# Gate chain and row sums moved between a mixer's projections, and the recurrence rewritten with one product per head and chunk in its chain

## The edit

The mixer's stages S_PREP and S_GATES go, and S_UW is joined to S_SCAN; their work is put elsewhere.

- **Order of the groups.** The 16-column group comes first (only its 16 columns are loaded), with the weights as the stationary operand: 24 products into 16 rows of one bank. Then the six channel groups, then fox_v. The loops over the groups are written out. Between the groups stand: after group 1 the small rows turned to columns (4 small products); after group 3 the cumulative sums (4 products); after group 4 one product that turns g and c to rows. PE waits after each until ACT has stored the result.
- **Gate chain.** DVE and ACT make it between the convolution's tiles and the copies of raw.
- **Row sums.** The squares are split too (ACT the high part, DVE square and low part), and PE sums them during group 7, three items behind each chunk, each in two single-pass products. The logarithm and exponentials are made in two parts, and the spread of each row is one single-pass product that sums both parts.
- **g and c over the partitions** both come from DRAM, in four transfers each of 128 columns.
- **Recurrence.** v_new is no longer made. With M_n = diag(exp(g_last)) - k_dec^T w per chunk, state_(n+1) = M_n state_n + k_dec^T u; M_n for all chunks ahead of the chain (DVE adds the diagonal). Outputs are u x (qk) plus state x (q_dec - w^T qk), for 128 tokens at a time. States 1 to 7 are kept in tmp; ACT and DVE store half of each.

Core of the diff:

```diff
+                weight_group(0, 1, small_product, small_done, x_chunk=lambda c: XP_MIX + c + 1)
+                mix_group(1)
+                small_to_columns()
+                pe.wait_ge(small_stored, 1)
+                mix_group(2)
+                mix_group(3)
+                cumulative_sums()
+                pe.wait_ge(cols_ready, 1)
+                mix_group(4)
+                sums_to_rows()
+                pe.wait_ge(rows_stored, 1)
+                mix_group(5)
+                mix_group(6)
+                mix_group(7, after_chunk=qk_row_sums)
+                pe.wait_ge(rs_ready, 1)
+                for i in range(N_QK):
+                    if i >= 4:
+                        pe.wait_ge(normed, i - 3)
+                    lhsT = sel_r[0:NROW2, i:i + 1].to_broadcast([NROW2, P]) if i < 8 else sel_pairs[0:NROW2, i - 8, :]
+                    mm(PS[:, 4 + i % 4, :], lhsT, rs_parts[0:NROW2, :], start=True, stop=True).then_inc(bc_done, 1)
...
+                def qk_row_sum(i):
...
+                    pe.wait_ge(sq_hi_ready, i + 1)
+                    mm(PS[0:NROW2, 4, :], lhsT, sq_hi[:, i % 2, :], start=i == 0, stop=False)
+                    pe.wait_ge(sq_ready, i + 1)
+                    mm(PS[0:NROW2, 4, :], lhsT, sq_lo[:, i % 2, :], start=False, stop=i == N_QK - 1).then_inc(ss_done, 1)
```

ACT's order around the groups (split_early and split_late are the chunks 0 to 3 and 4 to 7 of a group's weights):

```diff
+                split_late(3)
+                split_early(4)
+                raw_store(3)
+                sums_store()
+                split_late(4)
+                split_early(5)
+                rows_store()
+                raw_store(4)
...
+                split_early(7)
+                raw_store(6)
+                fn(raw[:, 12:16, 3:RW], raw[:, 12:16, 3:RW], ACT.Silu)
+                conv_silu(2)
+                act.drain()
+                i = 0
+                for c in LATE:
+                    while i < 3 * (c - DC // 2) + 2:
+                        qk_square(i)
+                        i += 1
+                    split_w(l, (MIX_GROUPS - 1) // 2, (MIX_GROUPS - 1) % 2, [c])
+                for i in range(i, N_QK):
+                    qk_square(i)
...
+                for t in range(NT):
+                    act.dma_start(gb[:, :, t * P:(t + 1) * P],
+                                  grow_dram[t * GH:(t + 1) * GH, :].rearrange("(o h) n -> o h n", o=1).to_broadcast([P, GH, P])).then_inc(gb_loaded, 16)
```

DVE's items of the row sums, and the recurrence on PE:

```diff
+                    v.tensor_tensor(sq_f[:, i % 2, :], x_i, x_i, ALU.mult)
+                    dve.drain()
+                    dve.wait_ge(sq_hi_ready, i + 1)
+                    v.tensor_tensor(sq_lo[:, i % 2, :], sq_f[:, i % 2, :], sq_hi[:, i % 2, :].bitcast(f32), ALU.subtract).then_inc(sq_ready, 1)
...
+                def step_products(t):
...
+                            last = mm(PS[:, 4 + n % 2, hs], w_neg[chunk_rows(n), t, hs], kd[chunk_rows(n), t, hs], start=True, stop=True)
...
+                        last = mm(PS[:, 6, hs], w_neg[:, t, hs], qk_t[:, t, hs], start=True, stop=True)
+                def next_state(n):
...
+                        last = mm(PS[:, b + h // 2, cols], kd[chunk_rows(n), t, hs], u_tok[chunk_rows(n), t, hs], start=h % 2 == 0, stop=n == 0 and h % 2 == 1)
...
+                        last = mm(PS[:, b + h // 2, cols], advance[:, n, hs], tmp[:, n, hs], start=False, stop=h % 2 == 1)
+                def outputs(t, hs_list):
...
+                        mm(PS[:, 7, hs], u_tok[:, t, hs], qk_t[:, t, hs], start=True, stop=False)
...
+                                last = mm(PS[:, 7, cols], tmp[:, n, hs], qd[:, h, n * CH:(n + 1) * CH], start=False, stop=n % 2 == 1)
+                for t in range(3):
+                    uw_products(t)
+                step_products(0)
+                uw_products(3)
+                next_state(0)
+                step_products(1)
+                next_state(1)
+                outputs(0, (0, 1))
+                step_products(2)
+                next_state(2)
+                outputs(0, (2, 3))
...
+                next_state(6)
+                outputs(2, (2, 3))
+                outputs(3, (0, 1, 2, 3))
```

More of the change, by code:

```diff
@@ L453, in parts_product, with weight_group @@
                 return mm(bank_ap, a_lo, b_hi, start=False, stop=final)
[L455 removed]
+            def weight_group(chunk0, tiles, product, done, free=None, x_chunk=None, after_chunk=None):
                 for c in range(DC):
@@ L543, in _, with small_product @@
-                last.then_inc(cums_done, 1)
-                pe.wait_ge(cums_stored, 1)
-                for h in range(GH):
-                    bank = 5 + h % 3
-                    if h >= 3:
-                        pe.wait_ge(gb_stored, h - 2)
-                    mm(PS[:, bank, :], sel(h, GH), row_T[0:GH, :], start=True, stop=True).then_inc(gb_done, 1)
-                stage_end(pe, l, S_GATES)
+                def small_product(c, m):
+                    return parts_product(PS[0:16, 7, :], w_hi[:, c % WCHUNKS, 0:16], w_lo[:, c % WCHUNKS, 0:16],
+                                         x_hi[:, c, :], x_lo[:, c, :], c == 0, c == DC - 1)
@@ new lines, in mix_group, with small_to_columns @@
+                def mix_group(p, after_chunk=None):
+                    i0, b0 = 4 * (p - 1), 4 * ((p - 1) % 2)
+                    product = token_tile(0, (x_hi, x_lo), 512) if p == MIX_GROUPS - 1 else channel_tile(b0, (x_hi, x_lo), SEQ)
+                    weight_group(DC * p, 4, product, proj_done, free=lambda m: (raw_stored, i0 + m + 1), after_chunk=after_chunk)
+                def small_to_columns():
+                    pe.wait_ge(small_rows_stored, 1)
+                    for t in range(NT):
+                        last = mm(PS[:, 7, t * 16:(t + 1) * 16], small_rows[0:16, t * P:(t + 1) * P], ident[0:16, 0:16], start=True, stop=True)
+                    last.then_inc(small_turned, 1)
@@ L620, in _ @@
                     for h in range(GH):
                         hs = slice(h * P, (h + 1) * P)
-                        last = mm(PS[:, n % 2, hs], w_T[:, h, t * P:(t + 1) * P], cur[:, hs], start=True, stop=True)
-                    last.then_inc(ws_done, 1)
-                    pe.wait_ge(vnew_ready, n + 1)
+                        for n in chunks:
+                            last = mm(PS[:, 4 + n % 2, hs], w_neg[chunk_rows(n), t, hs], kd[chunk_rows(n), t, hs], start=True, stop=True)
+                            if h == GH - 1:
+                                last.then_inc(step_done, 1)
@@ new lines, in _ @@
+                step_store(1)
+                qw_store(0)
+                uw_store(3)
+                state_half(1)
+                step_store(2)
+                step_store(3)
+                qw_store(1)
+                state_half(2)
+                step_store(4)
+                step_store(5)
+                qw_store(2)
+                state_half(3)
+                state_half(4)
+                step_store(6)
+                qw_store(3)
+                for n in range(5, SEQ // CH):
+                    state_half(n)
```

485 lines of the change are left out of this document (311 added, 174 removed).

## What the kernel has to compute

```
proj = rms_norm(x) @ w_in     # 1536 gdn q,k,v; 512 gate; 4 a; 4 b; 1536 fox q,k,v; 8 f
q, k, v = silu(causal_conv(proj[gdn q,k,v]));  q, k = l2_norm(q), l2_norm(k)
log_alpha = -exp(a_log)*softplus(a + dt_bias);  beta = sigmoid(b)
# gated delta rule, 4 heads of 128, chunks of 64 tokens; g = cumsum(log_alpha) in a chunk
t_inv = inverse(I + strict(beta k k^T decay));  w = t_inv @ (k beta exp(g));  u = t_inv @ (v beta)
for each chunk:
    v_new = u - w @ state
    o     = (q exp(g)) @ state + (q k^T decay) @ v_new
    state = state * exp(g_last) + (k exp(g_last - g))^T @ v_new
# forgetting attention, 8 heads of 64: logits q.k/8 + c_t - c_s, c = cumsum(log_sigmoid(f + bias))
x += concat(rms_norm(o) * silu(gate), o_fox) @ w_out
```

## Where the time went without the edit

| | |
|---|---|
| median of 3 executions | 4624.86 us (4617.79 to 4626.66) |
| the profiled execution | 4638.87 us, its span 4637.1 us |
| PE busy | 4297.2 us, 93% of the span |
| DVE, ACT, POOL busy | 2701.9, 1534.5, 1967.2 us |
| mean granted TensorE clock | 0.924 of full speed |
| chain that ended last | PE 64%, issue 23%, POOL 6%, DVE 3%, ACT 2% |

### One profiled run, no edit

The page is one execution under the profiler, slowest core; times in us unless marked ns, Lnnn a source line. Parts: engine busy times, 40 slices in busy tenths (PEclk is TensorE's granted clock), DMA queues, the critical chain, the costliest instruction groups (busy, mean ns, idle before and its releaser), DMA issues.

```text
span 4637.1 us, 65551 instructions
## 1 busy us (share of the span) xinstructions
PE 4297.2 (93%) x20162; PEld 3507.6 (76%) x20162; DVE 2701.9 (58%) x5793; ACT 1534.5 (33%) x2429; POOL 1967.2 (42%) x1210
## 2 busy tenths in 40 slices
PE   7879888899999998999888798888999999989998
PEld 6648666688888887888776586666888888878886
DVE  5043523247586867888751426232566777778886
ACT  3311434333333333333333114343333232333333
POOL 4221132334343436777442311423343434367773
PEclk9867688999999999999998667889999999999999
DMA  3200021224353537999621001212243535379996
GB/s 121 87 1 1 35 76 63 91 79 144 125 200 122 204 119 286 343 336 341 228 110 73 1 1 46 81 55 84 93 143 120 205 119 207 135 284 341 336 335 226
DMA packets 218467, 695.21 MB, mean 150 GB/s; under 512 B 28224, under 2 KB 60992, under 8 KB 210128
## 3 DMA queue, kind: packets, MB, share of 16 engines
q1 hardware_dynamic: 132656, 448.94, 27.7%
q0 software_dynamic: 45888, 138.58, 7.8%
q10 hardware_dynamic: 39776, 105.86, 6.1%
HBM read 590.49 MB, written 102.79 MB: 150 GB/s over the span
## 4 chain that ended last, share of the span: by engine, by line
PE 64%; issue 23%; POOL 6%; DVE 3%; ACT 2%; DVEq 1%; ACTq 1%; POOLq 1%; DMA 0%
PE PS L451 16%; PE PS L452 16%; PE PS L453 16%; POOL u_lo L1663 6%; PE PS L503 2%; PE PS L812 1%; PE PS L493 1%; PE PS L632 1%; PE PS L633 1%; PE PS L597 1%; PE PS L583 1%; PE PS L727 1%; PE PS L627 1%; PE PS L622 1%; PE PS L660 1%
## 5 line engine op out<-in xcount | busy, mean ns | idle before, releaser
L1663 POOL TENSOR_TENSOR u_lo<-u_raw,u_hi 128x1024 fp32r<-128x1024 f32 x256 | 625.9, 2445 | 970.1 <-ACT u_hi L1084 970.1
L451 PE MATMUL PS<-h_hi,u_hi 128*128 128x512 f32 x2048 | 806.1, 394 | 3.0 <-POOL u_lo L1663 1.9
L452 PE MATMUL PS<-h_lo,u_hi 128*128 128x512 f32 x2048 | 797.3, 389 | 0.0
L453 PE MATMUL PS<-h_hi,u_lo 128*128 128x512 f32 x2048 | 797.2, 389 | 0.0
L1600 POOL TENSOR_TENSOR w_lo<-wring,w_hi 128x512 fp32r<-128x512 f32 (+1 forms) x352 | 459.6, 1310 | 621.7 <-ACT w_hi L868 618.7
L451 PE MATMUL PS<-v_hi,g_hi 128*128 128x512 f32 x1536 | 602.9, 392 | 24.4 <-DVE v_lo L1561 12.7
L452 PE MATMUL PS<-v_lo,g_hi 128*128 128x512 f32 x1536 | 601.7, 392 | 0.0
L453 PE MATMUL PS<-v_hi,g_lo 128*128 128x512 f32 x1536 | 601.4, 392 | 0.0
L1084 ACT ACTIVATE u_hi<-u_raw 128x1024 fp32r<-128x1024 f32 x256 | 271.0, 1060 | 948.4 <-PE PS L453 890.9
L1165 ACT ACTIVATE v_hi<-v_raw 128x1024 fp32r<-128x1024 f32 x256 | 271.5, 1061 | 575.5 <-PE PS L453 545.5
L1681 POOL DMA_INDIRECT v_row<-in_expert_v,row_index x256 | 382.3, 1493 | 167.9 <-DVE X L1567 110.3
(11 more groups left out here) (299 smaller groups left out, 7249.1 us busy)
## 6 DMA issues: line engine op xcount, KB each, us to landing
u_raw<-in_expert_u SPq DMA_DIRECT2D x256, 512.0 KB, 3.5
v_raw<-in_expert_v SPq DMA_DIRECT2D x256, 512.0 KB
wring<-in_weights SPq DMA_DIRECT2D x44, 2048.0 KB, 7.9
acts_dram<-act_ring ACTq DMA_DIRECT2D x256, 256.0 KB, 2.0
saved<-acts_dram SPq DMA_DIRECT2D x64, 768.0 KB
gates_dram<-gstage ACTq DMA_DIRECT2D x16, 2048.0 KB, 7.5
gates<-gates_dram SPq DMA_DIRECT2D x64, 512.0 KB
crow_all<-crow_dram ACTq DMA_DIRECT2D x2, 2048.0 KB, 8.4
```

Of the source, the lines that this page charges most:

```text
L451: mm(bank_ap, a_hi, b_hi, start=first, stop=False)
L452: mm(bank_ap, a_hi, b_lo, start=False, stop=False)
L453: return mm(bank_ap, a_lo, b_hi, start=False, stop=final)
L1663: g.tensor_tensor(u_lo[:, slot, :], u_raw[:, slot, :], u_hi[:, slot, :].bitcast(f32), ALU.subtract).then_inc(ulo_ready, 1)
```

## A guess before measuring

TensorE, busy 93% of 4637.1 us, was the engine to free. Per layer 58 (projections, gates) + 46 (recurrence) - 1 (rest) = 103, two layers 206: 4419 us on the median's scale, range 4385 to 4500.

## Timing with the edit

Change in run time: -4.1%.

| | before | after |
|---|---|---|
| median | 4625.76 us (4617.79 to 4631.46) | 4433.74 us (4430.06 to 4437.93) |
| ratio, 95% interval | | 0.9586 [0.9569, 0.9604] |
| profiled execution, its span | 4638.87, 4637.1 us | 4431.63, 4429.9 us |
| PE busy | 4297.2 us | 4108.4 us |
| mean granted TensorE clock | 0.924 | 0.953 |

A forecast was written before the change was run, and what follows sets the result against it.

The forecast's parts named there:

- (a): Start of the projections: small 16-column group turned round takes 7 us, group 1 starts near 36 and ends at 60.
- (b): Five more groups, 112.5 us, PE stops of 1.5, 5.2 and 1.4 between; group 6 ends at 180.6, plus 1.6 for clock.
- (c): Group 7 with the row sums: 41.3 us against 22.0, item 0 summed at 9.5, 0 taken for GpSimd collisions.
- rival D: Group 7 runs at half clock, 55 us instead of 41: 4447 us, with POOL's collisions 4457; chance 0.08.
- one of my own signs of being wrong: Forecast counted as wrong if windows of the groups show a granted clock of less than 0.9.
- (d): End of the gates, the 16 spreads: 14 us at VectorE's pace plus 1.3; first key product at 238.8.
- Recurrence: u, w and recurrence per layer: PE work 35.3 us at full clock, 40 allowed against 86.2, 46 us gained.
- the walk: Recurrence's written order followed at full clock: PE waits only 0.8 us for an output store, end at 38; 40 allowed.
- The rest: Output norm 0, crow_all's transfer covered, loads 0, POOL's semaphores 1 us lost per layer.
- B: Recurrence stays at 1.2 GHz because of half-height products, 64+2 us, gain there only 20: 4471 us; chance 0.17.
- C: Short transfer pieces land late, gb by 6 us and crow_all by 16, 22 per layer: 4463 us; chance 0.10.
- E: PE's stops in the groups bring the clock to 1.2 GHz and it stays: slower than before, 4687 us; chance 0.03.

The follow-up runs named there:

- Experiment 8: Changed kernel with small columns, cumulative sums and sums to rows made inside groups 2, 4 and 5 instead of between groups: 4418.92 us, ratio 0.9543.
- experiment 4: Changed kernel with GpSimd leaving out the weight splits of chunks 3 to 7 of group 7: 4420.70 us, ratio 0.9546.
- Experiment 5: Changed kernel with the two gate activations run after gb's transfers are issued instead of before group 7's first square: 4423.01 us, ratio 0.9553.
- Experiment 7: Changed kernel with crow_all's four transfers issued after the output norm's exponential, one semaphore per tile: 4416.94 us, ratio 0.9542.
- experiment 2: Kernel before, old recurrence, PE's waits filled with unread products: 4612.0 us (0.9963) with 128 columns, 4614.34 us (0.9972) with 512.

## Review

### Why the prediction was right

By its own steps:

- **(a) Start.** The small group was taken at 7 us and took 7.1; group 1 started at 35.24 (36 forecast).
- **(b) Stops.** After group 1 PE goes on 1.6 us late (1.5); after group 3 4.6 (5.2), for just the chain named, as ACT's rows show:

```profile
105.33 2.04 ACT L1025 ACTIVATE raw<-PS 128x512 f32<-128x512 f32 x4
...
107.38 1.28 ACT L1038 ACT_TABLE_LOAD   x1
...
109.18 0.50 PE L477 MATMUL PS<-x_hi,w_hi 128*128 128x512 f32 x1 [3.16 <-ACTq L1042]
```

  after group 4 1.4 (1.4). The clock fell behind the second, 3.3 us at 0.52: group 4 takes 23.5 us from first to last product, 1.4 more than group 2, where I had added 1.6. The Trainium skill, "TensorE: Matmul & The Clock Gate", section "HAM oscillation — how this bites in real kernels", says that a burst of products behind a wait starts slow, and the trace agrees, with that window of 0.52. Group 7 began at 179.6 (forecast 182.2). Experiment 8 takes back 4.7 us by the end of group 6 for all stops and their clock, forecast 9.7, as the small products then cost time inside the groups.
- **(c) Group 7.** The failed step, 47.6 us instead of 41.3. "I take 0, as the last sums have slack at the chunks without items" is wrong: the subtractions stand on the chain of the sums in the chunks with items, four of them took 1.60 us instead of 0.69 beside GpSimd's splits, and without the splits the sums are 4.9 us shorter, 2.3 of them at the same clock (experiment 4). The Trainium skill, "SBUF — State Buffer", section "Who interferes with whom", has the rule, that a VectorE instruction with two SBUF inputs and a GpSimd one that reads SBUF get in each other's way, and by it I had worked out 5 us and then set it aside; the trace agrees with the rule, with 0.69 against 1.60 on VectorE's side and 1.30 against 1.34 to 1.65 on GpSimd's. The rest is clock: 0.66 from 180 to 195, from the stop of 3.8 us ahead of the first sum. An item without a collision was charged too high, 1.6 us where the rows show 1.36 from one subtraction to the next. I had forecast that stop, longer even (item 0 at 9.5 us after the start; it came at 6.8), but without the low clock behind it, which I had charged to the one in (b). Experiment 5 puts stop and clock together at 5.7 us, 7.3 in layer 2. This was rival D in a small part, and one of my own signs of being wrong: the window of group 7 shows less than 0.9.
- **(d) Tail.** 11.0 us instead of 15.3: VectorE goes at 0.60 to 0.66 per item, not 0.69 plus a gap of 0.2. The next begins before the duration of the last is over:

```profile
228.01 4.87 DVE L1514 TENSOR_TENSOR conv<-conv,PS 128x512 f32<-128x512 f32 x8 [1.79 <-PE PS L605]
```

  The operand in PSUM is not needed for that: in the timeline of experiment 4 a square, with its operands in SBUF, starts 0.61 us behind a subtraction too where neither waits (at 199.43 and 200.04 us).

  The mistakes in (a) to (c), 0.8 and 1.8 too long, 6.3 too short, and in (d), 4.3 too long, cancel: 238.25 for 238.8. The sum was better than its terms.
- **Recurrence.** The mechanism and the clock were right: 1.00 from end to end. PE's work was put too low, 35.3 us where PE is busy for 39.6. The 0.22 us for a product of 128 columns was right, also where the stationary operand changes with every product: inside a group the entries start 0.112 us apart, two to a product. What I had at nothing is the change between products on 128 and on 64 rows. A group of eight entries takes 1.09 us with such a change at both ends, 0.99 with one (L713 below, with L724 behind it), where 0.89 is the bare pace:

```profile
344.29 1.16 PE L693 MATMUL PS<-qk_t,conv 128*128 128x128 f32 x8
345.38 1.16 PE L704 MATMUL PS<-conv,kvb 64*128 64x128 f32 x8
346.47 1.16 PE L713 MATMUL PS<-tmp,hT 128*128 128x128 f32 x8
347.46 0.39 PE L724 MATMUL PS<-qk_t,conv 128*128 128x128 f32 x2
...
348.39 1.16 PE L686 MATMUL PS<-kvb,conv 64*128 64x128 f32 x16
349.49 1.16 PE L693 MATMUL PS<-qk_t,conv 128*128 128x128 f32 x8
```

  All 20 changes of the stage show it, 0.19 to 0.2 us each, 3.9 in all; no run takes it away, so it is read and not tested. Against it, L686 alternates between rows 0 to 63 and 64 to 127 and makes eight products in 1.10 us, the time of four: such pairs start together, which saves 1.8. A product of 64 columns takes 0.195 us, not 0.15, 1.3 more for 28. That leaves 0.9 of the 4.3 us not taken apart. The 0.15 was luck besides: it is half of 0.31, and 0.31 is an entry of the old order at half clock, not a product, which takes 0.62. At full clock it takes 0.36 in the old order, where each stands at a change of height:

```profile
404.01 0.43 PE L632 MATMUL PS<-qd,tmp 128*128 128x64 f32 x2
404.38 0.43 PE L633 MATMUL PS<-qk_t,tmp 64*128 64x64 f32 x2
404.74 0.69 PE L632 MATMUL PS<-qd,tmp 128*128 128x64 f32 x2
```

  The 2 us that I had allowed over the walk took up part of the difference, and 44.5 of the 46 us were gained.
- **The rest.** "Four issues instead of one on ACT (0.4 each)" failed: four issues of crow_all took 3.81 us (0.37, 0.61, 0.83 and 1.92), and the norm lost 2.7 us. Experiment 7 takes back 4.1. The transfer itself is covered. Attention's clock was no term at all, though the earlier trace rows had a stretch of it at 1.00; it gave 3.4 in one layer of the profiled run and nothing in the other.

Rivals. **B** falls: the windows read 1.00. Its argument, that today's recurrence never comes back up, was right for the old order as it stands (with the waits filled it came up for 3.4 us at a time, experiment 2) and says nothing about the new one. **C** falls: gb's four transfers of 256 KB in pieces of 512 bytes land 3.9 us after their issue, and move 1.05 MB in about 6 us, far from the 17 by pieces:

```profile
gb<-grow_dram ACTq DMA_DIRECT2D x4, 256.0 KB, 3.9
```

What cost time was their issue, of which C said nothing. **D** came true in part, 0.86 in group 7. **E** is far off: groups 1 to 6 run at 1.00 but for 3.4 us (6.8 in layer 2). The range of 4385 to 4500 was wide enough for the terms that turned out wrong (6.3, 4.3 and 2.7 us per layer), which in part cancelled.

### What to carry to other kernels

A rule about two engines that get in each other's way has its price on the chain, not in the busy time: ask which of the slowed instructions is waited for, and whether one buffer more carries the peaks. Issuing several transfers one behind another takes time of the queue that issues them; put that behind the last thing others wait for. Count products, not entries of the trace, and look at what stands between two products, not only at each one's columns. And when a gain shows at the next stage and not at the end, look at the granted clock of the stages between; fix the sum to the median with more than one profiled execution.

### What the hardware showed that was not expected

- The time that an engine's queue spends on issuing a transfer is not fixed: one transfer of 2 MB in 1024 pieces of 2 KB took ACT 0.36 us; of the four of 512 KB, also 1024 pieces each, the first took 0.37 and the fourth 1.92 to 2.07, and the four of gb with 512 pieces each 0.40 to 0.53. So the number of pieces in a transfer alone does not set it; it grew with the transfers issued just before. No run varied one of these alone:

```profile
477.60 0.36 ACTq L974 DMA_DIRECT2D crow_all<-crow_dram  x1
...
L1166 ACTq DMA_DIRECT2D crow_all<-crow_dram x8: 366/718/2070, 374.1 to 2581.1; - x8
DMA to landing us min/median/max: 3.9/6.0/7.3
```

- A PE that is busy without a gap can stay at the low clock: 20.0 us of PE busy in 20.0, at 0.50 (experiment 2). Another mixture of small products holds 1.00 at PE 39.6 in 42.
- A change between products on 128 and on 64 rows costs 0.19 us at full clock, and products on the two halves of the rows run in pairs, eight in 1.10 us (section above).
- The same attention, on the same data, has its clock come up 19 to 22 or 35 to 38 us after the first score, and takes 56.1 to 57.2 or 60.5 to 62 us. What decides is open: the runs differ only by a few us ahead of it. 13.7 us more at the low level cost 3.6.
- In groups 1, 3 and 6 a product of the projections takes 0.2333 us from start to start, in groups 4 and 5 0.229. The cause was not tried.
